# Cached attention as a running softmax over eight chunks of keys and values

### Which function is being tuned?

```python
NB, NS, HEADS, KVH, HEAD_DIM, PAST_LEN, PAGE_SIZE = 8, 4, 8, 2, 128, 2048, 128

def _select(scores, qpos, topk):
    keypos = jnp.arange(scores.shape[-1])
    allowed = keypos[None, :] <= qpos[:, None]
    scores = jnp.where(allowed[None], scores, -jnp.inf)
    _, sel = lax.top_k(scores, topk)
    valid = sel <= qpos[None, :, None]
    return sel, valid

def _gathered_attention(q, kg, vg, valid):
    B, Q = q.shape[0], q.shape[1]
    qg = q.reshape(B, Q, N_KV_HEADS, KV_GROUP, HEAD_DIM)
    logits = jnp.einsum('bqngd,bqjnd->bqngj', qg, kg).astype(jnp.float32) * (HEAD_DIM ** -0.5)
    logits = jnp.where(valid[:, :, None, None, :], logits, -jnp.inf)
    p = jax.nn.softmax(logits, axis=-1).astype(vg.dtype)
    o = jnp.einsum('bqngj,bqjnd->bqngd', p, vg)
    return o.reshape(B, Q, N_HEADS * HEAD_DIM)

def _merge_and_ffn(x, attn, cy, bg, ga, gb, w_oa, w_ob, w_o, ...):
    branch_a = attn @ w_oa
    branch_b = (bg * cy) @ w_ob
    mix = (jax.nn.sigmoid(ga) * branch_a + jax.nn.sigmoid(gb) * branch_b) @ w_o
    ...
```

### Which lines change?

Each of the eight chunks (two groups of four) is worked through to its values before the next one's are begun: logits, the maximum so far, the exponentials, the turned probabilities, the values, and an accumulator in SBUF that is rescaled by the change of the maximum. Keys have one set of four buffers and values the other. A key buffer is gathered anew as soon as its own turns are done, a quarter of a chunk at a time; value buffers after the chunk's values. The filler products are laid two after each quarter of a key chunk. The chunk's values come in the middle of the next chunk's key turns, and those of the last chunk in the middle of the output projection. VectorE's eight gate reciprocals (SG) and the split of the prompt rows are spread over the chunks.

```diff
@@ -148,6 +148,7 @@
 SLOT_FILL = [JOB_FILL * (j + 1) // len(JOBS) - JOB_FILL * j // len(JOBS) for j in range(len(JOBS))]
 GA_FILL = (4, 4) + (2,) * 22 + (6, 6)
...
@@ -311,9 +312,10 @@
             o += 2 * KW[r]
         TKX, ZK = at("TKX", [P, 544], F32, o), at("ZK", [P, 544], F32, o + 2176)
         JK = at("JK", [P, 544], BF16, o + 4352)
-        PS_S = at("PS_S", [P, KEYS_S], F32, off_m)
+        EX = at("EX", [P, 512 + RS], F32, off_m + 8192)
         KTX = KTR + [at(f"KTX{i}", [P, 512], F32, off_m + 2048 * i) for i in range(4)]
-        O_S = at("O_S", [P, KV_W], F32, off_m + 8320)
+        ACC = at("ACC", [P, KV_W], F32, off_m + 10368)
+        PTN = at("PTN", [P, P], F32, off_ahh + 18624)
         VT = at("VT", [P, KVH, R], F32, off_m)
         PALL = at("PALL", [P, P], F32, off_m + 1024)
         SCN = at("SCN", [P, P], F32, off_m + 2 * 4 * R)
...
-                def gather(j):
...
+                def gather(v, i, b4):
+                    pool.indirect_dma_start(KVB[v][b4][:].rearrange("p t d -> p (t d)"), None, (rows_k, rows_v)[v],
+                                            bass.IndirectOffsetOnAxis(ap=IDXH[:, i % 4, 4 * (i // 4) + b4:4 * (i // 4) + b4 + 1],
+                                                                      axis=0)
+                                            ).then_inc(kv_in[v][b4], 16)
+                def k_gather(i, b4):
+                    if i > 0:
+                        pool.wait_ge(kt_t, l * 64 + 8 * (i - 1) + 2 * b4 + 2)
+                        apart(pool, started)
+                    gather(0, i, b4)
+                def v_gathers(i):
+                    if i > 0:
+                        pool.wait_ge(pv_mm, l * CHUNKS + i)
+                        apart(pool, started)
                     for b4 in range(4):
...
-                def k_read(g, c):
...
-                def v_read(g, c):
...
+                        gather(1, i, b4)
                 gb_rest(0)
                 for s in range(2):
                     pool.wait_ge(mm_done[s], l * SLOT_USES[s] + slot_use(GB) + 1)
                     apart(pool, started)
-                gather(0)
+                for b4 in range(4):
+                    k_gather(0, b4)
                 gb_rest(1)
-                gather(1)
-                gb_rest(2)
...
-                    k_read(0, c)
-                    gather(2 + c)
-                gb_rest(3)
-                v_read(0, 0)
-                gather(6)
-                gb_rest(4)
-                v_read(0, 1)
-                gather(7)
-                v_read(0, 2)
-                gather(8)
-                gb_rest(5)
-                v_read(0, 3)
-                gather(9)
-                gb_rest(6)
...
-                    k_read(1, c)
-                    gather(10 + c)
-                gb_rest(7)
-                k_read(1, 3)
-                gather(13)
-                v_read(1, 0)
-                gather(14)
...
-                v_read(1, 1)
-                gather(15)
+                v_gathers(0)
+                for i in range(CHUNKS - 1):
+                    k_gather(i + 1, 0)
+                    k_gather(i + 1, 1)
+                    if i < CHUNKS - 2:
+                        gb_rest(i + 2)
+                    else:
+                        rest(0, l * USES[0] + phase_use(0, AO), 0)
+                    if i > 0:
+                        v_gathers(i)
+                    k_gather(i + 1, 2)
+                    k_gather(i + 1, 3)
+                v_gathers(CHUNKS - 1)
                 rest(1, l * USES[1] + phase_use(1, AO), 1)
...
                 def o_transposes(g):
                     pe.wait_ge(os_e, l * 2 + g + 1)
                     for n in range(KVH):
...
+                        tr = pe.transpose(PB[:, 1 - g, P + P * n:2 * P + P * n], ACC[:, HD * n:HD * n + HD], ident[:, :])
                     tr.then_inc(ot_t, 1)
-                for g in range(2):
-                    def k_transposes(t):
...
+                def k_turns(i, b4):
+                    pe.wait_ge(kv_in[0][b4], (l * CHUNKS + i) * 16 + 16)
+                    for n in range(KVH):
+                        if i + b4 > 0:
+                            pe.wait_ge(kt_e, l * 64 + 8 * i + 2 * b4 + n - 1)
+                            apart(pe, started)
                         for j in range(4):
...
+                            tr = pe.transpose(PS[1][:, n, P * j:P * j + P], KVB[0][b4][:, j, HD * n:HD * n + HD], ident[:, :])
                         tr.then_inc(kt_t, 1)
...
-                                  stop=True).then_inc(ls_mm, 1)
...
-                    def logits(q):
...
+                def logits(i):
+                    g, c = i // 4, i % 4
+                    if i == 5:
+                        pe.wait_ge(ot_e, l * 2 + 1)
+                    for n in range(KVH):
+                        pe.wait_ge(kt_e, l * 64 + 8 * i + 7 + n)
                         apart(pe, started)
                         for b4 in range(4):
...
-                                           QP[:, 4 * g + b4, n].rearrange("p h s -> p (h s)"), KTX[4 * (q % 2) + b4][:, :],
...
-                    k_transposes(0)
-                    k_transposes(1)
-                    for q in range(8):
-                        for t in range(4 * q + 2, min(4 * q + 6, 32)):
-                            k_transposes(t)
-                            if g == 1 and q in (1, 3) and t == 4 * q + 3:
-                                gb_products(1)
-                        gb_products(1)
-                        logits(q)
...
-                            o_transposes(0)
...
-                    pe.matmul(new_l, selb[:, g, :], MS[:, PAST:KEYS_S], start=False, stop=True).then_inc(ls_mm, 1)
...
-                    def pt_transposes(c):
...
-                    def values(c):
...
+                            pe.matmul(PB[32 * b4:32 * b4 + 32, i % 2, :], QP[:, 4 * g + b4, n].rearrange("p h s -> p (h s)"),
+                                      KTX[4 * n + b4][:, :], start=(n == 0), stop=False)
+                    if i == 0:
+                        pe.wait_ge(masks_ready, l + 1)
                         apart(pe, started)
...
-                    gb_products(6)
-                    pt_transposes(0)
-                    pt_transposes(1)
-                    gb_products((2, 4)[g])
-                    values(0)
-                    gb_products(4)
-                    pt_transposes(2)
-                    values(1)
-                    if g == 0:
-                        gb_products(6)
-                    pt_transposes(3)
-                    values(2)
-                    if g == 0:
-                        gb_products(6)
-                    pt_transposes(4)
-                    values(3)
-                    values(4)
+                    if c == 0:
+                        for b4 in range(4):
+                            for n in range(KVH):
+                                pe.matmul(PB[32 * b4:32 * b4 + 32, 2, 0:RS], QP[:, 4 * g + b4, n].rearrange("p h s -> p (h s)"),
+                                          KT[:, n, RP:R], start=(n == 0), stop=False)
+                        pe.matmul(PB[:, 2, 0:RS], selb[:, g, :], MS[:, PAST:KEYS_S], start=False, stop=True)
+                    pe.matmul(PB[:, i % 2, :], selb[:, g, :], MS[:, 512 * c:512 * c + 512], start=False, stop=True
+                              ).then_inc(ls_mm, 1)
+                def p_turns(i):
+                    pe.wait_ge(ls_exp, l * CHUNKS + i + 1)
+                    if i % 4 == 0:
+                        pe.transpose(PB[0:RS, 1 - i % 2, 0:P], EX[:, 512:512 + RS], ident[:, :])
+                    if i == 4:
+                        o_transposes(0)
+                    for j in range(4):
+                        tr = pe.transpose(PB[:, 2, P * j:P * j + P], EX[:, P * j:P * j + P], ident[:, :])
+                    tr.then_inc(pt_t, 1)
+                def values(i):
+                    pe.wait_ge(pt_e, l * CHUNKS + i + 1)
+                    if i > 0:
+                        pe.wait_ge(o_acc, l * CHUNKS + i)
+                    apart(pe, started)
+                    if i % 4 == 0:
+                        for b4 in range(4):
+                            pe.matmul(out_s[32 * b4:32 * b4 + 32, :], PTN[0:RS, 32 * b4:32 * b4 + 32], VN[0:RS, 5, :],
+                                      start=True, stop=False)
+                    for j in range(4):
+                        for b4 in range(4):
+                            if j == 0:
+                                pe.wait_ge(kv_in[1][b4], (l * CHUNKS + i) * 16 + 16)
+                            mm = pe.matmul(out_s[32 * b4:32 * b4 + 32, :], EX[:, P * j + 32 * b4:P * j + 32 * b4 + 32],
+                                           KVB[1][b4][:, j, :], start=(j == 0 and i % 4 > 0), stop=(j == 3))
+                    mm.then_inc(pv_mm, 1)
+                def gb_fill(i, n):
+                    if i < CHUNKS - 1:
+                        gb_products(n)
+                for i in range(CHUNKS):
```

(179 more changed lines are left out.)

88 lines of the change are left out of this document (1 added, 87 removed).

### Where does the old version spend its time?

One profiled execution on the slowest core, in us unless ns is written; L12 is line 12 of the kernel. 1 busy time (PEld: TensorE's weight loads), 2 busy tenths in 40 slices (PEclk: granted clock), 3 DMA queues, 4 the chain that ended last, 5 costly groups with the idle time before them and its releaser, 6 DMA issues.

```text
span 2279.2 us, 44182 instructions
## 1 busy us (share of the span) xinstructions
PE 2185.4 (96%) x17087; PEld 2043.4 (90%) x17087; DVE 1253.8 (55%) x2163; ACT 833.3 (37%) x1503; POOL 849.2 (37%) x448
## 2 busy tenths in 40 slices
PE   7999999999899999999999999999998999999997
PEld 7989899977699999999999889999776989999996
DVE  2889566575466513222577985565835672223146
ACT  4244344434413513222343443444443253223133
POOL 4423222246434233433542222222564532434340
PEclk9999999999999999999999999999999999999998
DMA  4432222258723122223333222222685322232331
GB/s 142 143 86 72 56 66 59 63 176 273 245 83 103 57 80 86 83 83 87 116 108 96 81 77 56 66 56 66 224 295 176 101 85 65 83 92 83 90 104 40
DMA packets 331211, 239.48 MB, mean 105 GB/s; under 512 B 10648, under 2 KB 310920, under 8 KB 331064
## 3 DMA queue, kind: packets, MB, share of 16 engines
q1 hardware_dynamic: 303768, 152.85, 23.7%
q0 software_dynamic: 21248, 77.07, 9.7%
q10 hardware_dynamic: 6048, 7.48, 1.0%
HBM read 232.42 MB, written 4.96 MB: 104 GB/s over the span
## 4 chain that ended last, share of the span: by engine, by line
PE 83%; DVE 6%; DMA 3%; ACT 3%; issue 2%; POOL 2%; SPq 1%; ACTq 0%; DVEq 0%; POOLq 0%
PE PS L662 61%; PE PS L643 9%; PE PS L1025 2%; PE PB L932 2%; PE PB L905 2%; DMA KVB<-in_cache_k_dram,IDXH 2%; PE PB L1039 1%; POOL KVB L574 1%; PE PB L785 1%; DMA KVB<-in_cache_v_dram,IDXH 1%; PE PB L1089 1%; DVE SQ L1805 1%; PE PB L917 1%; DVE X L1798 1%; PE PB L820 1%
## 5 line engine op out<-in xcount | busy, mean ns | idle before, releaser
L526 POOL TENSOR_TENSOR WL<-ST,WH 128x1024 fp32r<-128x1024 f32 x290 | 705.7, 2435 | 1255.4 <-ACT WH L1221 1255.0
L1221 ACT CAST WH<-ST 128x1024 fp32r<-128x1024 f32 x290 | 303.4, 1048 | 795.1 <-PE PS L662 647.9
L662 PE MATMUL PS<-AXh,WH 128*128 128x280 f32 (+2 forms) x2656 | 576.9, 299 | 4.5 <-ACT GE L1553 4.5
L662 PE MATMUL PS<-AXl,WH 128*128 128x280 f32 (+2 forms) x2656 | 555.9, 291 | 0.0
L662 PE MATMUL PS<-AXh,WL 128*128 128x280 f32 (+2 forms) x2656 | 554.7, 290 | 0.0
L662 PEld LDWEIGHTS PS<-AXh,WH 128*128 128x128 f32 x2656 | 417.5, 189 | 15.6 <-issue 13.5
L662 PEld LDWEIGHTS PS<-AXl,WH 128*128 128x128 f32 x2656 | 422.2, 189 | 0.0
L662 PEld LDWEIGHTS PS<-AXh,WL 128*128 128x128 f32 x2656 | 420.5, 189 | 0.0
L662 PE MATMUL PS<-AHh,WH 128*128 128x280 f32 (+1 forms) x1152 | 243.8, 293 | 3.5 <-DVE AHl L2246 3.5
L662 PE MATMUL PS<-AHl,WH 128*128 128x280 f32 (+1 forms) x1152 | 240.9, 290 | 0.0
L662 PE MATMUL PS<-AHh,WL 128*128 128x280 f32 (+1 forms) x1152 | 240.2, 290 | 0.0
(11 more groups left out here) (296 smaller groups left out, 3161.5 us busy)
## 6 DMA issues: line engine op xcount, KB each, us to landing
ST<-in_w_in_dram SPq DMA_DIRECT2D x114, 512.0 KB, 3.8
ST<-in_w_up_dram SPq DMA_DIRECT2D x64, 512.0 KB, 4.0
ST<-in_w_down_dram SPq DMA_DIRECT2D x64, 512.0 KB, 3.5
ST<-in_w_conv_out_dram SPq DMA_DIRECT2D x16, 512.0 KB, 3.6
ST<-in_w_attn_out_dram SPq DMA_DIRECT2D x16, 512.0 KB, 4.4
ST<-in_w_o_dram SPq DMA_DIRECT2D x16, 512.0 KB, 3.6
XIN<-in_x_prompt_dram ACTq DMA_DIRECT2D x4, 512.0 KB, 7.7
o_y_dram<-NAT ACTq DMA_DIRECT2D x3, 512.0 KB, 2.7
```

Source lines behind the costliest of these rows:

```text
L526: pool.tensor_tensor(WL[slot][:, :, :], ST[s][:, :, :], WH[slot][:, :, :].bitcast(F32), ALU.subtract).then_inc(lo_done[s], 1)
L662: mm = pe.matmul(out[:, h, 0:w], x[:, k, :], y[:, k, r0 + w * h:r0 + w * h + w], start=(k == 0 and y is hi and x is WH[slot]), stop=(k == ...
L1221: act.copy(WH[slot][:, :, :], ST[s][:, :, :]).then_inc(hi_done[s], 1)
```

### How fast was the old version?

| what | value |
|---|---|
| median of three runs | 2274.39 us (2272.96 to 2277.73) |
| profiled execution | 2281.04 us, span 2279.2 us, granted clock 0.987 |
| TensorE, VectorE, GpSimd, ScalarE busy | 96%, 55%, 37%, 37% of the span |
| first key turn of the first layer's stage | 491.80 us after the span's start |
| mask matmul of one chunk (32x512) | 0.39 us |
| four turns of probabilities | 0.60 us |
| first round of key gathers, 500 to 510 us | 339 GB/s |
| one gather of 512 KB, issue to landing | 4.1 to 8.0 us, median 6.2 |

### Faster or slower?

New time over old: 0.9892, so faster.

The kernel after the change takes 2253.39 us (median of 4 runs, 2252.51 to 2255.63), against 2276.06 us of the kernel before measured with it (median of 4): a ratio of 0.9892 with a 95% interval of 0.9878 to 0.9907, 22.7 us less by the medians. (The ratio is not the quotient of the two medians, 0.9900, which lies inside its interval; by the ratio the gain is 24.6 us.) The profiled runs differ by more (spans 2250.7 and 2279.2 us, 28.5 us), since that run of before lay above its median; some 5 us of this lie outside the changed stage, most of it between the two layers' stages, where both programs are the same, and are not counted here. One run of the kernel before, at 8581.56 us beside the last experiment, lay far off all others and is left out of every number.

The account below looks back on a forecast made before the run. TensorE was taken to set the time: 114 us of work plus waits of 8, 3 and 6 us make a stage of 131 us, 10 less in each layer, about 20 in all, so 2255 us, range 2240 to 2274.

Parts of the forecast that it names:

- the wait that the prediction named: Near the old stage's end: TensorE waits for values requestable only once earlier buffers are free, no filler left, clock 0.66.
- TensorE's work is unchanged: Changed stage: the change leaves TensorE's work alone; what TensorE loses there are waits.
- 114 us of work and 27 us of losses: Old first-layer stage, 141.7 us to the first output projection: some 114 work, about 27 waits and low clock.
- the 14.7 counted: One chunk's TensorE work (key turns, logits, values, probability turns, filler), with overlaps: near 14.7 us.
- The transfers just keep up: New stage's chunks: 4.7 MB each take 14 us at 339 GB/s, so transfers just keep up.
- the old order's wait for the first keys: Start of the stage: the wait for the first keys stays in the new order, charged at 3 us.
- One microsecond of waits for each chunk: Key turns after logits: ScalarE's copies come late behind exponentials; TensorE waits about 1 us a chunk, 8 us.
- The way to "slower" that the prediction named: Four-engine chain in every chunk: turns wait 3 us instead of 1, both layers lose 32 us, 2286 us; slower 0.09.
- Six microseconds for the open end: Last chunk: no filler, so its sum, scaling, turn and split stand open, charged at 6 us.
- The prediction's 131 us: New stage of one layer up to the output projection: 131 us, 10 less than before.

Follow-up runs that it names:

- the last experiment: Kernel before with 14 of 16 gathers a layer left out and three of VectorE's eight prompt-row splits moved behind the output scaling: 2249.75 us, ratio 0.9871.

### Why was the prediction right, and which of its steps missed?

The forecast was 2255 us, 20 us less than before, in a range of 2240 to 2274; measured were 2253.39 us, 22.7 us less (ratio 0.9892, interval 0.9878 to 0.9907).

**The main cause.** The old order's last two value chunks of the second group in each layer were fetched late: their buffers came free only as the two chunks ahead of them were used up, and the filler had been spent by then. TensorE waited for values 4.8 us in the first layer and 6.7 us in the second, and ran on at a granted clock of 0.66 in the worst 5 us of the first layer and 0.57 in the second. With only these two chunks left unfetched the old kernel took 2264.83 against 2280.63 us, 15.8 us less, and its two stages (from a layer's first key turn to the product behind the output projection's first weight tile) 12.4 us less; with 14 of 16 gathers left out it took 17.2 us less, and the stages 17.0. The new order with 14 of its 16 left out has stages only 4.8 us shorter. This is the wait that the prediction named, and it makes some 12 of the 23.2 us that the stages gained.

**What stood behind it, and was missed.** The prediction took the end of the old stage as a matter of transfers and clock alone. With the transfers gone, the new order was still 11.05 us ahead of the old one, and in the old one a wait of 4.4 and 4.2 us for VectorE had appeared where the values had been waited for, since the scaling of the group's output stood behind eight splits of the prompt rows (their rounding to a high and a low part). Moving three of the splits behind the scaling, still without the transfers, took another 8.0 us off the two stages, to a ratio of 0.9871, and left no difference clear of noise to the new order without its later transfers (0.9875; each interval reaches 0.002 to either side, some 5 us). So late transfers and late VectorE work at the end account for the gain to within that noise; a gain of the running softmax as such is not shown. It was not tried whether moving the splits alone, with all transfers in, helps the old order; its trace has only 0.7 us of wait for the scaling there. Nor did any run ask earlier for the old order's last values in buffers of their own, or put the gate reciprocals back in the new one, so the share of each part of the change is open.

**TensorE's work is unchanged: right.** The old stage was put at 114 us of work and 27 us of losses ahead of the projection. Both kernels have 17087 matmuls, and a new chunk takes 15.07 us, a gap of 0.29 us with it, against the 14.7 counted. Eight times 14.7 would be 118, but the last chunk has no filler; the first layer's new stage holds 114.8 us beside its waits (12.3) and the projection (9.0).

**"The transfers just keep up": right, with the words "asked for early" carrying it.** From 520 to 600 us the new stage moved 291 to 342 GB/s in stretches of 20 us, and the two stages waited 1.1 and 0.8 us for keys. The prediction let the old order's wait for the first keys stay, at 3 us: too much by 1.9 in the first layer. With filler behind each of the first turns the first chunk has no such wait, and the 1.1 us stand ahead of the second. With key chunks asked for whole, once all turns of the one before were done, it waited 34.1 us in the first layer alone and the kernel took 2329.23 us.

**One microsecond of waits for each chunk: too much.** The charge of 8 us a layer was for key turns held up by copies behind the exponentials. In the steady chunks the gap is 0.29 us; with 1.84 and 0.86 us in the last chunk, the first layer has 4.7 us, 3.3 less than charged. The two filler products behind each quarter cover the rest, and they are not optional: with the eight products in a lump a chunk took 18.11 us and the kernel 2309.15 us, slower than before. The way to "slower" that the prediction named, 3 us at each turn of the chain, is what that kernel showed.

**Six microseconds for the open end: too little.** Waits there were 2.78, 1.54 and 1.28 us, and the half projection and the values also met a clock of 0.81 to 0.85; TensorE needed 9.0 us for projection matmuls that took 6.2 before. That is 5.6 us of waits and 2.8 us of slow projection, 8.4 together. The prediction's 131 us for a stage end ahead of the projection; with its 6.2 us they make 137, and the stages came out at 136.1 and 136.2 us. That closeness is in part luck: 3.3 and 1.9 us too much stand against 2.4 too little and 1.7 that were not in the sum, of which 0.7 are a wait for a weight tile from GpSimd and 0.5 the last probability turns at a low clock.

**The projection laid around the last values** was not singled out in the prediction, and no worth of it shows: put behind the values, the ratio was 0.9890 against 0.9892.

### What carries over to other kernels?

When a stage mixes fetched work with filler, look at its end first: count which transfers can be asked for only once the last buffers come free, and whether filler is left to cover them. The wait behind the one that ends last hardly shows before it is removed (0.7 us here, then 4.4); check what another engine still has queued ahead of the small operation that everybody waits for. A finer interleave pays only with both its conditions, early requests by the piece and filler between every two steps of the chain: without the first it cost 76 us, without the second 56 us, more than twice the gain itself.

### What did the runs show of the hardware that was not expected?

A VectorE operation on one number a partition took 2.34 us where the same operation takes 0.16 us, while GpSimd worked on a weight tile (timeline of the kernel after, start us and us):

```profile
610.05 2.36 POOL L521 TENSOR_TENSOR WL<-ST,WH 128x1024 fp32r<-128x1024 f32 x1
```

```profile
610.10 2.34 DVE L2122 TENSOR_TENSOR st<-st 128x1 f32<-128x1 f32 x1
612.48 0.16 DVE L2123 TENSOR_TENSOR st<-st 128x1 f32<-128x1 f32 x1
```

It began 0.05 us behind GpSimd's and ended 0.03 us behind it (612.44 and 612.41). This makes up most of the 2.78 us that TensorE waited for the last exponentials. With the later transfers left out, GpSimd does this tile some 5 us earlier, beside another small VectorE operation, and now that one is long (2.41 us, where it takes 0.22 with no GpSimd beside it):

```profile
604.85 2.41 DVE L2137 SCALAR_TENSOR_TENSOR st<-st 128x1 f32<-128x1 f32 x1 [3.00 <-PE PB L1060]
604.88 2.36 POOL L521 TENSOR_TENSOR WL<-ST,WH 128x1024 fp32r<-128x1024 f32 x1 [15.19 <-PE PB L1060]
...
610.70 0.16 DVE L2124 TENSOR_TENSOR st<-st 128x1 f32<-128x1 f32 x1
```

The operation that had taken 2.34 us takes 0.16, and the wait for the last exponentials is 0.8 us. In the old order without transfers a split met the same (2.73 in place of 0.71 us, beside 2.51 us of GpSimd). The Trainium skill, "GPSIMD Engine Reference", section 1, Specifications, says that GpSimd's interfaces to SBUF are shared with VectorE, with contention for VectorE instructions in a 2-port perf mode or with two SBUF inputs; the delayed split and the delayed operation on one number have two, and the trace agrees. An operation with one input was held too: in the kernel before, a rounding of the prompt rows took 2.82 us where it takes 0.42, beside 2.35 us of GpSimd. Whether it ran in such a mode the trace does not show.

The clock fell in both orders' ends, and in the two kernels with gaps in every chunk. With the keys asked for late it was 0.87 and 0.90 over two stretches of 30 us with 21.6 and 25.1 us of TensorE busy, against 1.00 in the even part of the new order with 19.4 of 20 us busy; with the filler in a lump it was 0.89, 1.00, 0.85 and 0.92 in four such stretches, so gaps of this size did not lower it everywhere. Where it fell, a wait cost more than its length: the late keys added 65 us of waits for them, and the two stages grew by 80 us. By the Trainium skill, "TensorE: Matmul & The Clock Gate", Part 1, the array's default state is throttled and activity releases it, at 1.2 or 2.4 GHz; the fall behind idle stretches agrees with that.
